# A decoder step on one core: compression pages in two homes, a K ring of two slots, one weight slot refilled in halves

### What is the reference?

```python
h = rms_norm(x, norm_w)
q_n, kv_c, kv_s, kv_w, g_n, z_n, q_d, k_d, v_d, z_d = split_proj(h @ w_in)      # 1024 columns in, 4096 kept, 8 chunks of 512
hid = silu(einsum('bnlgd,lde->bnge', blocks(kv_c) + pos_emb, w1))               # first layer of the compression
kc, vc = einsum('bnge,ef->bngf', hid, w2)                                       # second layer, for keys and for values
p_cmp = masked_softmax(q_n . kc)                                                # scores over compressed blocks
idx = top_k(p_cmp @ overlap, 16)                                                # blocks to gather from the selection cache
o = [p_cmp @ vc, softmax(q_n . k_sel[idx]) @ v_sel[idx], softmax(q_n . k_win) @ v_win]
a = softmax(q_d1 . k_d1) - lam * softmax(q_d2 . k_d2)                           # differential attention
o_d = rms_norm(a @ v_d)
y = x + concat(o_nsa * silu(z_n), o_d * silu(z_d)) @ w_out
```

### What was edited?

Compression pages of even rows live in `proj`, those of odd rows in the upper half of `ring`, so the pages of row b+1 are loaded in eight pieces during turn b, one piece behind each K load. The K ring and the weights share the lower half of `ring`: K has two slots instead of four, and there is one slot of weights, refilled in two halves, the first when the last tile of the old chunk has used it, the second when that tile is done. `first_layer` is cut into its K and V half, and a turn mixes them with seven K steps (six before) and two tiles. The late part has 12 tiles instead of 16, and the steps of compressed attention stand in other tiles. V steps 0 to 14 go between the last five tiles; 20 V steps in all stand ahead of the loop (8 before). From V step 16 on the ring has four slots again. The gathers start when the index is ready, without waiting for the projection's end, and their results are used at duos 4 and 36 (12 and 44 before). The load of `w_out` stands behind all V loads (ahead of the last four before). The buffers of probabilities, exponentials and masked V products move to match. The amount of work and of bytes stays as it was.

```diff
-        w_ring = ring[:, 8192:16384].rearrange("p (s k n) -> p s k n", s=2, k=KC)
+        w_now = ring[:, 4096:8192].rearrange("p (k n) -> p k n", k=KC)
-        cmp_home = {0: proj[:, :, C_KVC:COLS], 1: ring[:, 0:8192].rearrange("p (t n) -> p t n", t=TILES)}
+        cmp_home = {0: proj[:, :, C_KVC:COLS], 1: ring[:, 8192:16384].rearrange("p (t n) -> p t n", t=TILES)}
...
-        K_STEPS, K_TURN, K_LATE = 64, 6, (3, 2, 2)
-        V_EARLY = 8
+        K_STEPS, K_TURN, K_LATE = 64, 7, 3
+        V_EARLY, V_PAIRS = 20, 16
-        SEL_AT = (12, 44)
+        SEL_AT = (4, 36)
...
             def load_w(c):
+                for half in range(2):
+                    if c == 1:
+                        sp.wait_ge(s("proj_ready"), 4)
+                        sp.wait_ge(s("new_proj_ready"), 1)
+                    elif half == 0:
+                        sp.wait_ge(s("new_proj_ready"), c)
+                        sp.wait_ge(s("w_first_used"), c - 1)
+                    else:
+                        sp.wait_ge(s("proj_ready"), 4 * c)
...
             def load_k(n):
-                if n >= 4:
-                    sp.wait_ge(s("k_used"), n - 3)
+                if n >= 2:
+                    sp.wait_ge(s("k_used"), n - 1)
...
+            for b in range(1, DEC):
+                more = b < DEC - 1
+                if more:
+                    sp.wait_ge(s("pre_ready"), b)
+                    load_cmp(b + 1, 0, 1)
+                for n in range(K_TURN):
+                    if n == K_TURN - 1 and b % 2:
+                        load_w(b // 2 + 2)
+                    load_k(k_of_turn(b) + 2 + n)
+                    if more:
+                        load_cmp(b + 1, n + 1, n + 2)
...
             for v in range(64):
-                if v == 60:
-                    sp.wait_ge(s("sel_tensor"), sel_step(1, "sel_out"))
-                    sp.dma_start(w_out, src["w_out"][:, :, :]).then_inc(s("w_out_in"), 16)
+                if v == 2:
+                    load_w(7)
                 load_v(v)
+            sp.wait_ge(s("sel_tensor"), sel_step(1, "sel_out"))
+            sp.dma_start(w_out, src["w_out"][:, :, :]).then_inc(s("w_out_in"), 16)
...
-            for b in range(2, DEC):
-                at = K_TURN * (b - 2)
-                first_layer(b)
-                for n in range(at, at + 4):
-                    k_step(n)
+            for b in range(1, DEC):
+                at = k_of_turn(b)
+                first_layer(b, 0)
+                k_step(at)
+                k_step(at + 1)
...
+                tile(2 * b + 4)
+                second_layer(b - 1)
+                if b % 2 == 0:
+                    new_projection(b // 2 + 1)
+                if b != 6:
+                    k_step(at + 2)
+                    k_step(at + 3)
+                    first_layer(b, 1)
+                k_step(at + 4)
+                k_step(at + 5)
+                tile(2 * b + 5)
+                if b == DEC - 1:
+                    second_layer(b)
+                k_step(at + 6)
+            late = k_of_turn(DEC)
+            for i in range(12):
+                tile(20 + i)
+                if i < 5:
+                    k_step(late + K_LATE * i)
+                    k_step(late + K_LATE * i + 1)
+                if i >= 7:
+                    at = 3 * (i - 7)
+                    v_step(at)
+                    v_step(at + 1)
...
+                if i >= 7:
+                    v_step(3 * (i - 7) + 2)
...
             pool.wait_ge(s("index_ready"), 1)
-            pool.wait_ge(s("proj_ready"), 32)
-            pool.wait_ge(s("proj_kept"), 32)
-            pool.dma_start(dst["p_dv"][:, :].rearrange("(t p) n -> p t n", p=P), proj[:, :, C_VD:C_VD + 512]).then_inc(s("p_dv_stored"), 16)
```

More of the change, by code:

```diff
@@ L341, in turn_home, with k_page, v_page, k_of_turn @@
             return proj[:, :, col:col + P]
[L343 to L350, removed]
+        def k_page(n):
+            return n % 2, 64 * (n // 2 + 1)
+        def v_page(v):
+            if v < V_PAIRS:
+                return v % 2, 64 * (K_STEPS // 2 + v // 2 + 1)
+            u = v - V_PAIRS
+            return u % 4, 64 * (u // 4 + 1 + ((K_STEPS + V_PAIRS) // 2 if u % 4 < 2 else 0))
+        def k_of_turn(b):
+            return K_TURN * (b - 1)
+        def pick_round(b):
+            return 8 * b + 8 - V_EARLY
         def duo(j):
@@ L387, in page_dmas, with load_cmp @@
                     sp.dma_start(to(g), rows).then_inc(done, 16)
-            def load_cmp(b):
-                home = cmp_home[int(b == 1)]
-                for n in range(PAGES // 4):
+            def load_cmp(b, first, last):
+                home = cmp_home[b % 2]
+                for n in range(first, last):
                     page_dmas(src["cmp_cache"], b * PAGES + 4 * n,
                               lambda g: home[:, (4 * n + g) // 8, 256 * ((4 * n + g) % 8):256 * ((4 * n + g) % 8) + 256],
-                              s("cmp_in_ring" if b == 1 else "cmp_in"))
+                              s("cmp_in_ring" if b % 2 else "cmp_in"))
@@ L411, in load_v @@
+                u = v - V_PAIRS
+                if v < 2:
+                    sp.wait_ge(s("k_used"), K_STEPS - 1 + v)
+                elif u in (2, 3):
+                    sp.wait_ge(s("proj_ready"), 32)
+                    sp.wait_ge(s("new_proj_ready"), NCHUNK)
+                elif u < 2:
+                    sp.wait_ge(s("v_used"), v - 1)
                 else:
                     sp.wait_ge(s("v_used"), v - 3)
-                page_dmas(src["dv_cache"], (v // 8) * PAGES + 4 * (v % 8), lambda g: k_ring[:, v % 4, g, :], s(f"page_in{v % 4}"))
+                page_dmas(src["dv_cache"], (v // 8) * PAGES + 4 * (v % 8), lambda g: k_ring[:, slot, g, :], s(f"page_in{slot}"))
@@ L459, in _ @@
[L459 to L462, removed]
+            load_cmp(1, 0, 8)
+            load_k(0)
+            load_k(1)
+            for b in range(1, DEC):
[9 more added lines that the diff above has]
+                        load_cmp(b + 1, n + 1, n + 2)
@@ L509, in new_projection @@
             def new_projection(c):
-                name, count = w_turn(c)
                 if c > 0:
-                    pe.wait_ge(s(name), count)
+                    for half in range(2):
+                        pe.wait_ge(s(f"w_in{half}"), 16 * c)
                     pe.wait_ge(s("new_proj_used"), c)
@@ L517, in new_projection, with first_layer @@
                         last = mm(banks[32 * j:32 * j + DEC, 5, :], xt[:, j + 4 * m, SEQ:SEQ + DEC],
-                                  w_ring[:, c % 2, j + 4 * m, :], start=m == 0, stop=m == 1, tile_position=(0, 32 * j))
+                                  w_now[:, j + 4 * m, :], start=m == 0, stop=m == 1, tile_position=(0, 32 * j))
                 last.then_inc(s("new_proj_ready"), 1)
[L521 to L538, removed]
+            def first_layer(b, kv):
+                if kv == 0:
+                    pe.wait_ge(s("cmp_in_ring" if b % 2 else "cmp_in"), 16 * PAGES * (b // 2 + 1))
+                    if b > 0:
+                        pe.wait_ge(s("hid_ready"), b)
+                rows = cmp_home[b % 2].rearrange("p t (g k h l n) -> p k h l t g n", g=8, k=2, h=2, l=LP)
+                for lp in range(LP):
+                    for half in range(2):
+                        for g in range(2):
+                            to = banks[64 * g:64 * g + 64, kv, 1 - half:1 - half + UNITS].rearrange("p (t b n) -> p t b n", t=TILES, b=8)
+                            last = mm(to, w1[:, kv, half, lp, :], rows[:, kv, g, lp, :, :, :], start=lp + half == 0,
+                                      stop=lp == LP - 1 and half == 1, tile_position=(0, 64 * g), skip_group_check=True)
+                if kv == 1:
+                    last.then_inc(s("pre_ready"), 1)
             def second_layer(b):
@@ L564, in k_step @@
                 i, b = n // 8, n % 8
-                pe.wait_ge(s(f"page_in{n % 4}"), 64 * (n // 4 + 1))
+                slot, count = k_page(n)
+                pe.wait_ge(s(f"page_in{slot}"), count)
                 if b == 0 and i >= 2:
@@ L572, in k_step, with v_step, pick @@
                     last = mm(banks[32 * j:32 * j + 32, 6 + i % 2, :], q_blk[:, j, b, :],
-                              k_ring[:, n % 4, :, P * j:P * j + P], start=b == 0, stop=b == DEC - 1,
+                              k_ring[:, slot, :, P * j:P * j + P], start=b == 0, stop=b == DEC - 1,
                               tile_position=(0, 32 * j))
                 last.then_inc(s("k_used"), 1)
+            def v_step(v):
+                b, st = v // 8, v % 8
+                slot, count = v_page(v)
+                pe.wait_ge(s(f"page_in{slot}"), count)
+                if v == 0:
+                    pe.wait_ge(s("probs_kept"), 4)
+                if st == 0 and b > 0:
+                    pe.wait_ge(s("o_diff_kept"), b)
+                for i in range(4):
```

(197 more changed lines are left out.)

455 lines of the change are left out of this document (156 added, 299 removed).

### What does the profiler show before the change?

The page is one execution under the profiler, slowest core; times in us unless marked ns, Lnnn a source line. Parts: engine busy times, 40 slices in busy tenths (PEclk is TensorE's granted clock), DMA queues, the critical chain, the costliest instruction groups (busy, mean ns, idle before and its releaser), DMA issues.

```text
span 967.8 us, 14190 instructions
## 1 busy us (share of the span) xinstructions
PE 827.7 (86%) x4877; PEld 405.5 (42%) x4877; DVE 451.1 (47%) x972; ACT 190.0 (20%) x484; POOL 143.3 (15%) x166
## 2 busy tenths in 40 slices
PE   6979959596959697999999995866988988886998
PEld 2545524242424242445443663322733433534443
DVE  2323212416210514777765207646368667276843
ACT  1200020002000100212231311323134333143200
POOL 0000000000000010001001056751175730000000
PEclk9989989888888888999999976798599999777999
DMA  9977375867686759797966056893379894662011
GB/s 338 322 234 255 128 234 200 293 215 247 238 276 222 218 212 355 274 344 256 337 222 227 1 208 216 313 373 123 123 278 373 302 374 149 269 254 87 1 43 45
DMA packets 122018, 222.07 MB, mean 229 GB/s; under 512 B 15946, under 2 KB 48883, under 8 KB 120475
## 3 DMA queue, kind: packets, MB, share of 16 engines
q1 hardware_dynamic: 115514, 203.79, 60.4%
q0 software_dynamic: 6432, 17.38, 5.2%
HBM read 215.25 MB, written 10.04 MB: 233 GB/s over the span
## 4 chain that ended last, share of the span: by engine, by line
PE 54%; POOL 13%; issue 9%; SPq 9%; DVE 8%; DMA 7%; ACT 1%; POOLq 0%; DVEq 0%; ACTq 0%
PE banks L558 13%; PE banks L536 13%; POOL ring L1832 13%; SPq L387 7%; PE banks L966 6%; PE banks L572 4%; DMA ring<-in_dk_cache 4%; PE banks L504 3%; PE banks L913 2%; PE banks L839 1%; PE banks L517 1%; DVE att L1618 1%; SPq L382 1%; PE banks L883 1%; DMA ring<-in_dv_cache 1%
## 5 line engine op out<-in xcount | busy, mean ns | idle before, releaser
L558 PE MATMUL banks<-ring,xt 128*128 128x512 f32 x448 | 198.7, 597 | 0.0
L1832 POOL DMA_INDIRECT ring<-in_sel_cache,index x128 | 123.5, 965 | 97.0 <-issue 58.3
L558 PEld LDWEIGHTS banks<-ring,xt 128*128 128x128 f32 x448 | 83.4, 191 | 104.8 <-issue 104.8
L572 PE MATMUL banks<-ring,small 128*32 128x512 f32 x512 | 71.4, 682 | 57.6 <-DMA ring<-in_dk_cache 57.6
L536 PE MATMUL banks<-proj,wide 128*64 128x256 f32 x896 | 107.7, 405 | 0.0
L1183 ACT ACTIVATE wide<-banks,att 128x128 f32<-128x128 f32 (+3 forms) x128 | 66.4, 523 | 171.0 <-DVE att L1618 171.0
L1349 DVE TENSOR_SCALAR small<-small 128x510 f32<-128x510 f32 x8 | 3.4, 427 | 205.4 <-ACT small L1035 188.7
L771 PE MATMUL banks<-ring,small 128*32 128x512 f32 x512 | 79.1, 697 | 9.0 <-DMA ring<-in_dv_cache 8.5
L536 PEld LDWEIGHTS banks<-proj,wide 128*64 128x64 f32 x896 | 67.3, 147 | 45.7 <-issue 16.2
L1020 ACT ACTIVATE proj<-banks,x_rs 128x512 f32<-128x512 f32 x32 | 22.0, 687 | 216.5 <-PE banks L558 208.1
L839 PE MATMUL banks<-consts,wide 128*128 128x128 f32 x240 | 45.9, 320 | 18.3 <-DVE xt L1642 6.8
(11 more groups left out here) (336 smaller groups left out, 911.4 us busy)
## 6 DMA issues: line engine op xcount, KB each, us to landing
ring<-in_dk_cache SPq DMA_DIRECT2D x256, 256.0 KB
ring<-in_dv_cache SPq DMA_DIRECT2D x256, 256.0 KB
proj<-in_cmp_cache SPq DMA_DIRECT2D x224, 128.0 KB, 2.2
ring<-in_w_in SPq DMA_DIRECT2D x7, 2048.0 KB, 10.3
ring<-in_x_nat SPq DMA_DIRECT2D x2, 2048.0 KB
ring<-in_cmp_cache SPq DMA_DIRECT2D x32, 128.0 KB, 4.1
ring<-in_w_out SPq DMA_DIRECT2D x1, 4096.0 KB, 12.5
out_s_win<-in_win_nat SPq DMA_DIRECT2D x1, 4088.0 KB
```

Of the source, the lines that this page charges most:

```text
L558: last = mm(banks[:, 3 + n % 2, :], xt[:, k, P * t:P * t + P], w_ring[:, c % 2, k, :], start=k == 0, stop=k == KC - 1)
L572: last = mm(banks[32 * j:32 * j + 32, 6 + i % 2, :], q_blk[:, j, b, :], k_ring[:, n % 4, :, P * j:P * j + P], start=b == 0, stop=b == DEC - 1,
L1832: nc.gpsimd.indirect_dma_start(out=sel_kv[:, q, m, :], out_offset=None, in_=src["sel_cache"][:, :], in_offset=bass.IndirectOffsetOnAxis(ap ...
```

### How long did it take before?

| what | value |
| --- | --- |
| profiled execution | 969.63 us, its span 967.8 us |
| PE busy | 827.7 us (86%), 4877 matmuls |
| VectorE (DVE) / ScalarE (ACT) / GpSimd (POOL) busy | 451.1 / 190.0 / 143.3 us |
| granted TensorE clock, mean | 0.891 |
| bytes moved | 222.07 MB, mean 229 GB/s over the span |
| stretch 100 to 197 us (two turns of the page stage) | PE busy 75.19 of 97 us, clock 0.88, DMA share 0.64, 212 GB/s |
| stretch 417 to 480 us (second half of the projection) | PE busy 62.93 of 63 us, clock 0.97, DMA share 0.89, 324 GB/s |
| stretch 560 to 660 us (start of the attention loop) | PE busy 73.48 of 100 us, clock 0.75, DMA share 0.79, 274 GB/s |

### Faster or slower?

New time over old: 1.0584, so slower.

The kernel became slower: 1027.40 us, median of ten runs (1018.61 to 1037.47), against 970.45 us of the kernel before in the same sessions; the ratio is 1.0584 (95% interval 1.0544 to 1.0625). The profiled execution of the kernel after took 1031.93 us, its span is 1030.1 us.

What follows compares the result with a forecast made beforehand. The prediction took the page stage to be bound by the order of one load queue, not bandwidth. From 968 us it took 28 us net there and 15 us for gathers and w_out, giving 925 us, range 890 to 962 us.

Steps and rivals of the forecast that it cites:

- That the K waits at the turn ends go: Page stage: PE's 57.6 us of K-page waits, 12 waits, two per turn, can go; net gain there about 28 us.
- the premise that the next row's pages flow during the turn: Page stage: with two homes for compression pages, the next row's pages load during the turn, so turn-end waits can go.
- About 5 us at each turn end, 30 us in all: Page stage: new first-layer waits for the last piece of the next row's pages, at six turn ends.
- The K load that I named: Load queue at a turn's end: a K load waiting for the turn's last K step, ahead of the last compression piece.
- The two slots: Page stage: K slots bring about 30 us at turn ends; V-step slot waits take about what moving V steps gains.
- the strongest way to the other side: Refill waits of about 2 us at 40 K and early V pairs; 110 us new waits, about 1000 us; slower: 0.13.
- The loop: Attention loop: earlier gathers remove the 11.9 us selection wait, later w_out most of 8.5 us for V; some 15 us.

### Why was the prediction wrong?

The prediction was 925 us (890 to 962) and faster with 0.82; the kernel took 1027 us. The main cause of the slowdown is the order of the one load queue in the page stage. Of the eight pieces of compression pages that are loaded in a turn (the stretch from one row's first layer to the next row's), one stands ahead and seven stand each behind a K load, and a K load waits until a K step has freed its slot. So the queue stops with one piece issued until the turn's first K step, which comes behind the first layer, and then issues all other loads late. PE waited 71.5 us for those pages at six turn ends, more than the 57.6 us of K waits that the change removed. Issuing the same pieces earlier, with nothing else changed, took all 71.5 us away and brought the kernel to about 957 us (967.49 us by its plain median), at most 1.15% under the kernel before. The second cost, which the same run shows left over, is the two slots for K and V pages: PE still waited 36.0 and 20.4 us for them.

- **That the K waits at the turn ends go: right, and worth nothing by itself.** They went, from 57.6 us to 0.3 us at the old place. The pages that came late were other ones: the premise that the next row's pages flow during the turn held for the first of eight pieces only, until the turn's first K step.
- **About 5 us at each turn end, 30 us in all: this step failed.** I had the place right, the last compression piece behind a K load and a first layer that needs it at once, but priced it as one landing. Measured were 8.0 to 15.8 us each, 71.5 us. What stood there was no single load: the queue issued nothing for some 14 us of the turn (135.8 to 150.1 us), then a group of four loads every 2.39 us at best, and still had four groups to issue when PE had one K step left. The K load that I named, which waits for the turn's last step, was not what held the pages in the turn from 139.9 to 195.3 us: its step ended at 183.1 us, and the queue came to it at 187.7 us. That the first layer still waited 66.9 us with four slots (weight loads left out, the order as it is after the change) shows the same, since with them the queue's entries wait for the same steps.
- **The two slots: mis-sized too.** Apart from the turn ends the sum had nothing for K slots, and for V slots "about as much" as moving V steps gains, a few us. The kernel after waits 28.0 us for K pages and 22.6 us for V pages. With the weight loads left out and the pieces ahead, four slots in place of two took the time from 958 to 880 us. I had named two-slot refills as the strongest way to the other side: 80 us of them and 30 us at the turn ends, 110 us of new waits and about 1000 us. New waits were 122 us, but split the other way: 50.6 us for the slots and 71.5 us at the turn ends.
- **Slower clock after each wait: left out.** In the first 4.3 us after a wait of 15.8 us the granted clock was 0.63, between its two levels of 0.50 (1.2 GHz) and 1.00 (2.4 GHz); in the next 4.3 us of unbroken work it was 1.00:

```profile
139.93:144.20 4.27, 4.27 (x26) 2.56 (x28) 0.00 (x0) 0.00 (x0) 0.00 (x0) 0.63 0.02 8
144.20:148.50 4.30, 4.30 (x42) 2.57 (x38) 0.00 (x0) 0.00 (x0) 0.00 (x0) 1.00 0.00 0
```

  (the columns are PE, weight loads, VectorE, ScalarE and GpSimd busy, clock, DMA share, GB/s). The six first-layer halves behind the waits took 55.8 us in place of 42.8 us at full clock, 7.13 us each, so 13 us more. In the two kernels without weight loads and with the pieces ahead, fewer waits went with less busy time: four slots in place of two took 43.7 us of waits away and 34.9 us of PE busy time for the same matmuls, at a mean clock of 0.931 in place of 0.897. The Trainium skill, "TensorE: Matmul & The Clock Gate", section "What's actually happening", says that the throttled state is the default and that activity releases it; the trace agrees: the half that followed the wait took 8.65 us, halves that followed unbroken work took 7.13 us.
- **The loop: right in size.** I had 15 us for the earlier gathers and the later load of the output weights. PE's idle time in the loop fell from 56.4 to 42.1 us, 14.3 us. The wait for the selection pages (11.9 us) went and that for V pages fell by 5.4 us, 17.3 us together; its other waits grew by some 3 us, so the close match is partly luck. The loop is 30 us shorter, but 16 us of that is PE work, for the most part the twelve V steps that moved ahead of it. No run took the gathers alone.

The misses add up to about the error of 102 us: 41.5 us at the turn ends (71.5 against 30), some 47 us for the slots (28.0 us of K and 19.5 us of V waits ahead of the loop) and some 11 us of clock (a first layer behind these waits took 16.8 us on average, against the 14.9 us that I had put). That the sum fits this well is partly luck, as the terms overlap.

On why a second home for the pages did not help by itself: the Trainium skill, "DMA: Bandwidth & Descriptors", section "Anatomy of one DMA — SWDGE (gpsimd) path", says that DMA engines do not wait on semaphores; the wait happens on the sequencer that issues, before dispatch. The trace agrees, for loads that SyncE issues: in the kernel after, the queue waited 173.4 us for K steps, with compression loads behind it that had nothing to wait for, and 99.4 us with the pieces ahead.

### What carries over to other kernels?

A second buffer for a stream brings nothing while its loads stand, in an in-order queue, behind loads that wait for a consumer downstream of that very stream: look for a hole in the queue's own timeline and follow what ends it. Put loads that are free to go ahead of those that wait for a slot, and enough of them to cover the hole; here that was one edit of three lines and 60 to 70 us. Fewer slots in a ring are priced by the time from freeing a slot to the landing of its refill, against the work until its next use; with two slots and pairs of steps in a row this was not hidden, with four it was (958 against 880 us, without the weight loads).

### What did the runs show of the hardware that I had not expected?

A group of four page loads, each with its address from the page table, occupied the queue for 2.39 us, whether it moved 0.5 MB of compression pages or 1 MB of K pages (152.49 to 154.89 us, 150.10 to 152.49 us). Back to back and issued in this way, compression pages alone therefore go no faster than 0.5 MB in 2.39 us, about 219 GB/s, and the 15 groups of a turn (eight pieces, seven K loads) take 36 us, against some 39 us of PE work. So at a turn of 38.7 us, which the kernel with four slots, the pieces ahead and no weight loads reached, the queue was all but full: from 100 to 340 us it waited 8.4 us.
